# Log decays of the state-space branch from running sums: rows broadcast by DMA and columns subtracted on GpSimd, in place of four matmuls per head group

## The chip, the cores and the metric

One core of one Trainium2 chip runs the whole layer in one program. The metric is device time in microseconds (us), the median of several executions. TensorE does the matmuls, VectorE and ScalarE the elementwise work, GpSimd some elementwise work and, through its own queue, DMA transfers. SyncE issues the weight loads.

## What is computed

One layer of a streaming encoder on 256 positions of width 2048: a state-space branch (64 heads in 8 groups) and a latent attention branch read the same input, are gated, merged and projected, and a retrieval layer follows. The part that matters here is the scan of the state-space branch, where every pair of positions (l, s) with s <= l has a weight, the exponential of the sum of log steps between them:

```python
def segsum_exp(a):
    cs = jnp.cumsum(a, axis=-1)
    diff = cs[..., :, None] - cs[..., None, :]
    n = a.shape[-1]
    mask = jnp.tril(jnp.ones((n, n), dtype=bool))
    return jnp.exp(jnp.where(mask, diff, -jnp.inf))
...
    ad = (dt * a).reshape(b, nc, CHUNK, g, hg).transpose(0, 3, 4, 1, 2)
    decay = segsum_exp(ad)
    cb = jnp.einsum('bclgn,bcsgn->bgcls', cc, bc)
    y_diag = jnp.einsum('bghcls,bcsghp->bclghp', cb[:, :, None] * decay, xdt)
```

The kernel uses chunks of 128 positions instead of 64, which gives the same sums: two blocks of 128 positions (`BLK` = 2), and per head group eight heads (`HG` = 8), so per group the decays are 128 x (2 x 8 x 128) numbers, `mt` in the kernel, with s on the partitions and l along the row.

## The kernel before

The program runs in stages. Every weight unit of 1 MB goes the same way: SyncE loads it into `raw` (four buffers); ScalarE rounds it to its high part `whi` (line 1141, function `hi`); VectorE subtracts to get the low part `wlo` (line 1578, function `lo`); TensorE multiplies with high and low parts (lines 716, 717 and 722 where weights are the stationary operand, 691, 692 and 697 where the activations are). `whi` and `wlo` have two buffers each, so the high part of unit n waits until TensorE is done with unit n-2. Order on each engine is the order in the code; engines meet at semaphores.

The state-space stage goes over the eight head groups, two per loop trip. A group has ten units, u+0 to u+9: four for x (`channel_unit`, into PSUM `ps`), u+4 and u+5 for B and C (16 row chunks each), and u+6 to u+9 for z. Between the units TensorE does the small work of the group:

- after u+2, the transposes of the previous group's gated output `yg` (line 982, `turn_y`), and then `log_decays((0, 1))`; after u+3, `log_decays((2, 3))`. One of these matmuls (line 930) multiplies a strictly lower triangle of ones with `rad`, 128x512, the log steps of four heads spread over an upper triangle; the result in PSUM `aux` is the log decay between all pairs of positions, for four heads of one block.
- after u+6, the transposes of x; after u+7, the three products `cbm` of B and C; after u+9, the output matmuls (lines 973 and 975), which read `mt` and `xdt` and raise `y_done`.

GpSimd makes `rad` (line 2296), then x times step (`xdt`, `xend`) and x times skip weight (lines 2305 to 2311). In the same queue it issues the transfers of the adaLN modulation (`ada2`, line 2268): per group four chunks of two halves, 512 KB each, into two buffers. A half may be issued when VectorE has used the half before it in that buffer. VectorE adds each half up (`ada2` of VectorE, lines 1625 and 1627): chunk 0 before the low part of u+4, chunk 1 between the low parts of u+4 and u+5, chunks 2 and 3 late in the group.

ScalarE takes the exponential of the log decays out of `aux` into `mt` (line 1337), two before the high part of u+5, two behind it. VectorE multiplies `mt` with `cbm` after the low part of u+9 (line 1928).

VectorE's order inside a group is: chunk 0, low part u+4, chunk 1, low part u+5, sixteen convolution operations on x (they read `ps`), low part u+6, convolutions of B and C with low parts u+7 between and u+8, u+9 behind, `cbm` and `mt`, chunks 2 and 3 with the next group's low parts between, then `yg` from `aux`, its product with the gate, and its scaling (line 1953), which the transposes of the next group wait for.

Of the kernel before, what the change touches and what calls it, by code (L numbers as in the profile page):

```python
# [8 lines left out]
F32 = mybir.dt.float32  # L9
# [4 lines left out]
ALU = mybir.AluOpType  # L14
# [4 lines left out]
P = 128  # L19
# [115 lines left out]
def build(nc, a, out, stop="all"):  # L135
    ctx = ExitStack()
    with ctx:
# [32 lines left out]
        st = sm("st", [P, 64])  # L170
        acc = sm("acc", [P, 2, W])
# [27 lines left out]
        ckT_lo = at("ckT_lo", 154 * KB, [P, RC, SEQ], F32R)  # L199
        yT = at("yT", 126 * KB, [P, 2 * DC, SEQ])  # L200
# [54 lines left out]
        rad = at("rad", 182 * KB, [P, 2, 4, P])  # L255
# [285 lines left out]
        ada_rows = nc.dram_tensor("ada_rows", (1, ADA_ALL * W), F32, kind="Internal").ap()  # L541
        x1_kept = nc.dram_tensor("x1_kept", (SEQ, D), F32, kind="Internal").ap()
# [125 lines left out]
        def _(pe):  # L668
# [63 lines left out]
            pe.sem_inc(diff_done, 2)  # L732
# [167 lines left out]
            if on("mla"):  # L900

                pe.wait_ge(adt_ready, 1)
                pe.wait_ge(o_read, 4)
                mm(aux[:, 2, 0:HEADS], strict, adt[:, 0, :], start=True, stop=True)
                mm(aux[:, 2, HEADS:2 * HEADS], upper, adt[:, 1, :], start=True, stop=True).then_inc(cum_ready, 1)
# [12 lines left out]
            if on("ssd"):  # L918
                def ssd_pair(i, first):
                    for g in range(2):  # L920
# [3 lines left out]
                        def log_decays(ks):  # L924

                            for k in ks:
                                pe.wait_ge(rad_ready, grp * 4 + (k + 1))
                                if k >= 2:
                                    pe.wait_ge(decay_exp, grp * 4 + (k - 1))
                                mm(aux[:, 3 - k % 2, :], strict, rad[:, k % 2, :, :].rearrange("p h l -> p (h l)"),  # L930
                                   start=True, stop=True).then_inc(diff_done, 1)

                        for q in range(4):
# [28 lines left out]
                        pe.wait_ge(decay_exp, grp * 4 + 4)  # L962
# [170 lines left out]
        def _(act):  # L1133
# [170 lines left out]
            if on("mla"):  # L1304
# [5 lines left out]
                F(fromst[:, :], aux[:, 2, HEADS:2 * HEADS], ACT.Exp).then_inc(decay_ready, 1)  # L1310
# [17 lines left out]
            if on("ssd"):  # L1328
                def ssd_pair(i, first):
                    for g in range(2):  # L1330
# [25 lines left out]
                        hi(U_SSD, u + 7, i, N_SSD)  # L1356
                        act.wait_ge(conv_done, grp * 6 + 6)
# [211 lines left out]
        def _(dve):  # L1569
# [305 lines left out]
            if on("ssd"):  # L1875
# [3 lines left out]
                def ssd_pair(i, first):  # L1879
                    for g in range(2):  # L1880
# [44 lines left out]
                        for k in range(4):  # L1925
                            dve.wait_ge(decay_exp, grp * 4 + (k + 1))
# [8 lines left out]
                        dve.wait_ge(y_done, grp + 1)  # L1935
# [318 lines left out]
        def _(pool):  # L2254
# [195 lines left out]
```

## Time and profile before

| what | value |
|---|---|
| median of 3 timed runs | 2733.26 us (2732.73 to 2734.89) |
| span of the profiled execution, first to last instruction | 2736.6 us |
| TensorE busy | 2371.4 us, 87% of the span |
| VectorE busy | 2055.5 us, 75% |
| ScalarE busy | 1007.8 us, 37% |
| GpSimd busy | 883.5 us, 32% |
| state-space stage in that execution | about 480 to 1035 us |

The profile page gives busy time per engine over the whole span, an average over stages with different limits; a busy share says nothing about which engine paces a stage. The page names engines PE (TensorE), PEld (its weight loads), DVE (VectorE), ACT (ScalarE), POOL (GpSimd) and SP (SyncE). The page gives the span of the profiled execution and no other time for it.

### The profile page before, as it was taken

The numbers are of one execution on the slowest core, as the hardware profiler recorded it, in microseconds if no ns is written. First come the engines' busy times: TensorE is split into PE (matmuls) and PEld (weight loads), VectorE is DVE, ScalarE is ACT, GpSimd is POOL, SyncE is SP. The second block draws the span as 40 slices with busy tenths as digits, with TensorE's granted clock in tenths as the row PEclk, the third lists the DMA queues.
The fourth block names the chain that finished last, engine by engine and source line by source line (L and its number), as shares of the span: only waits on it lengthen the run. The fifth ranks groups of instructions, "written<-read, shape, count | busy, mean of one in ns | idle before, by whom it ended". The sixth has DMA issues, their size and how long they took to land.

```text
span 2736.6 us, 38178 instructions
## 1 busy us (share of the span) xinstructions
PE 2371.4 (87%) x14404; PEld 1975.2 (72%) x14404; DVE 2055.5 (75%) x2511; ACT 1007.8 (37%) x1436; POOL 883.5 (32%) x745
## 2 busy tenths in 40 slices
PE   3799999999999999999969776666667699999994
PEld 3689999888888889999859766656566664444441
DVE  6777679778888786444575899999999786665577
ACT  2245443344444444433343222227777750000000
POOL 0000011222222220000001466656666554444354
PEclk9799999999999999999989888887777799999997
DMA  9766669566666665555745999999999879999997
GB/s 381 290 216 239 218 236 345 209 216 216 216 215 216 213 212 177 185 185 184 264 181 191 355 410 419 420 403 392 405 407 399 348 259 414 413 414 414 414 412 254
DMA packets 143723, 817.88 MB, mean 299 GB/s; under 512 B 16552, under 2 KB 19232, under 8 KB 69328
## 3 DMA queue, kind: packets, MB, share of 16 engines
q0 software_dynamic: 93200, 477.21, 44.7%
q1 hardware_dynamic: 48480, 335.95, 33.2%
q10 hardware_dynamic: 1888, 2.59, 0.3%
q8 instruction: 106, 1.74, 0.3%
q14 instruction: 49, 0.40, 0.0%
HBM read 811.46 MB, written 4.23 MB: 298 GB/s over the span
## 4 chain that ended last, share of the span: by engine, by line
PE 63%; DVE 25%; issue 4%; DMA 4%; ACT 3%; POOL 1%; ACTq 0%; DVEq 0%; POOLq 0%
PE aux L1122 15%; DVE rrow L2145 12%; PE ps L716 9%; PE ps L717 9%; PE ps L722 9%; PE ps L691 4%; PE ps L692 4%; PE ps L697 3%; DVE rrow_first L2145 2%; DVE ada_acc L1647 1%; PE aux L973 1%; DMA dskip<-in_D_skip 1%; DMA ada_in<-in_p_ada 1%; DMA vden<-in_p_vd 1%; PE aux L930 1%
## 5 line engine op out<-in xcount | busy, mean ns | idle before, releaser
L1578 DVE TENSOR_TENSOR wlo<-raw,whi 128x2048 fp32r<-128x2048 f32 x216 | 497.3, 2303 | 323.0 <-ACT whi L1141 312.8
L1141 ACT ACTIVATE whi<-raw 128x2048 fp32r<-128x2048 f32 x216 | 412.2, 1911 | 685.3 <-PE ps L722 528.0
L2175 DVE SCALAR_TENSOR_TENSOR ps<-vrow,acc,ps 128x1024 f32<-128x1024 f32 x235 | 302.6, 1288 | 176.4 <-DMA vrow<-in_p_vg,acc 156.7
L2354 POOL DMA_INDIRECT rrow<-in_peer_u,acc x222 | 359.8, 1621 | 220.1 <-DVE dots L2145 115.3
L2145 DVE CUSTOM_DVE_ANT_0 rrow<-rrow,h 128x2048 f32<-128x2048 f32 x175 | 391.1, 2289 | 9.1 <-DMA rrow<-in_peer_u,acc 8.6
L716 PE MATMUL ps<-h_hi,whi 128*128 128x256 f32 x1552 | 389.2, 291 | 1.3 <-DVE h_lo L2033 1.3
L717 PE MATMUL ps<-h_lo,whi 128*128 128x256 f32 x1552 | 377.0, 283 | 0.0
L2354 POOL DMA_INDIRECT vrow<-in_p_vg,acc x256 | 252.3, 986 | 255.5 <-DVE ps L2175 173.5
L716 PEld LDWEIGHTS ps<-h_hi,whi 128*128 128x128 f32 x1552 | 297.9, 192 | 16.2 <-issue 14.1
L717 PEld LDWEIGHTS ps<-h_lo,whi 128*128 128x128 f32 x1552 | 298.2, 192 | 5.8 <-issue 5.7
L1064 PE MATMUL aux<-hT,rT 128*128 128x128 f32 x1792 | 235.8, 295 | 72.6 <-ACT rT L1472 71.8
L1064 PEld LDWEIGHTS aux<-hT,rT 128*128 128x128 f32 x1792 | 228.1, 210 | 82.6 <-issue 68.4
L2268 POOL DMA_DIRECT2D ada_in<-in_p_ada x128 | 69.3, 542 | 675.6 <-DVEq L1734 534.3
L1122 PE MATMUL aux<-vden,wt 128*128 128x512 f32 x512 | 241.5, 594 | 0.0
L1627 DVE SCALAR_TENSOR_TENSOR acc<-ada_in,csil,acc 128x512 f32<-128x512 f32 x240 | 184.8, 770 | 37.0 <-DMA ada_in<-in_p_ada 24.2
L722 PE MATMUL ps<-h_hi,wlo 128*128 128x256 f32 x1552 | 202.1, 283 | 0.0
L722 PEld LDWEIGHTS ps<-h_hi,wlo 128*128 128x128 f32 x1552 | 193.3, 192 | 0.0
L1156 ACT ACTIVATE st<-st,con 128x2 f32<-128x2 f32 (+1 forms) x18 | 5.2, 294 | 507.4 <-DVE st L1605 507.1
L1122 PEld LDWEIGHTS aux<-vden,wt 128*128 128x128 f32 x512 | 97.8, 191 | 123.6 <-issue 123.6
L1472 ACT ACTIVATE rT<-ps 128x1024 f32<-128x1024 f32 x112 | 110.8, 1021 | 173.1 <-PE ps L1054 165.7
L1086 PE MATMUL aux<-oh 128*128 128x128 f32 x512 | 87.8, 333 | 93.8 <-ACT oh L1518 87.7
L1054 PE MATMUL ps<-con,rrow 128*128 128x128 f32 x752 | 128.5, 344 | 40.9 <-DMA rrow<-in_peer_u,acc 40.9
(353 smaller groups left out, 4318.9 us busy)
## 6 DMA issues: line engine op xcount, KB each, us to landing
raw<-in_p_in SPq DMA_DIRECT2D x104, 1024.0 KB, 4.9
ada_in<-in_p_ada POOLq DMA_DIRECT2D x128, 512.0 KB
vden<-in_p_vd SPq DMA_DIRECT2D x64, 1024.0 KB
ada_in<-in_p_ada SPq DMA_DIRECT2D x32, 1024.0 KB, 9.2
raw<-in_p_so SPq DMA_DIRECT2D x32, 1024.0 KB, 4.8
raw<-in_p_mo SPq DMA_DIRECT2D x16, 1024.0 KB, 7.1
raw<-in_p_bc SPq DMA_DIRECT2D x16, 1024.0 KB, 7.1
raw<-in_p_mix SPq DMA_DIRECT2D x16, 1024.0 KB, 4.8
```

The lines of the kernel that those rows point to most:

```text
L716: mm(o, wh, x_hi[:, k, :], start=(k == 0 and first), stop=False, skip_group_check=True)
L717: mm(o, wh, x_lo[:, k, :], start=False, stop=False, skip_group_check=True)
L722: last = mm(o, lo[:, kc, c:c + width], x_hi[:, k, :], start=False, stop=(k == klast), skip_group_check=True)
L1054: last = nc.tensor.transpose(ps[:, half, t // 4, (t % 4) * P:(t % 4) * P + P], row_tile(r)[:, c:c + P], ident)
L1064: last = mm(aux[:, 3, j * P:j * P + P], rT[:, kc, :], hT[b][:, kc, :], start=(kc == 0), stop=(kc == DC - 1), skip_group_check=True)
L1122: last = mm(aux[:, 2 * b + n, :], wt_column(b, 2 * u + q), vden[:, u % 4, q, n * W:n * W + W], start=(u == 0 and q == 0), stop=(u == NVU - ...
L1141: F(whi[:, n % 2, :, 0:cols_], raw[:, n % 4, :, 0:cols_], ACT.Copy).then_inc(hi_ready, 1)
L1578: V.tensor_tensor(wlo[:, n % 2, :, 0:cols_], raw[:, n % 4, :, 0:cols_], whi[:, n % 2, :, 0:cols_].bitcast(F32), ALU.subtract).then_inc(lo_ ...
L1627: last = V.scalar_tensor_tensor(acc_, tile[:, kc, :], csil[:, k:k + 1], acc_, ALU.mult, ALU.add)
L2145: last = V.tensor_tensor_reduce(row, row, h2[:, b, :], 1.0, 0.0, ALU.mult, ALU.add, dots[:, k, e:e + 1])
L2175: last = V.scalar_tensor_tensor(o, row, w, o, ALU.mult, ALU.add)
L2354: return G.indirect_dma_start(out=dst, out_offset=None, in_=table, in_offset=bass.IndirectOffsetOnAxis(ap=eid_all[:, r:r + 1], axis=0))
```

## The change

The log decay between s and l is the running sum at l minus the running sum at s. Before the state-space stage, two more matmuls give the running sums of all heads and blocks in both orientations: with positions on partitions (`cum`) and with heads on partitions, 128 rows of 128 sums, which ScalarE copies to `cumrow` and stores once to DRAM (`cum_rows`).

In the stage, `log_decays`, `rad` and their semaphores are gone. GpSimd loads eight rows of `cum_rows`, 1024 numbers, to all 128 partitions of `mt`, once per block; it waits for the previous group's output matmuls first, since they read `mt`. Then it subtracts the column of running sums (`cum`) and takes the minimum with zero, so that the exponential of the unused half does not overflow. ScalarE's exponential works in place on `mt`, once per block; the second one now stands behind the high part of u+7.

```diff
@@ TensorE, group loop
-                        def log_decays(ks):
-
-                            for k in ks:
-                                pe.wait_ge(rad_ready, grp * 4 + (k + 1))
-                                if k >= 2:
-                                    pe.wait_ge(decay_exp, grp * 4 + (k - 1))
-                                mm(aux[:, 3 - k % 2, :], strict, rad[:, k % 2, :, :].rearrange("p h l -> p (h l)"),
-                                   start=True, stop=True).then_inc(diff_done, 1)
...
-                                log_decays((0, 1))
-                            if q == 3:
-                                log_decays((2, 3))
@@ ScalarE, before the state-space stage
+                F(fromst[:, :], aux[:, 2, P + HEADS:P + 2 * HEADS], ACT.Exp)
+                F(cum[:, :], aux[:, 2, P:P + BLK * HEADS], ACT.Copy)
+                F(cumrow[:, :], aux[:, 2, 2 * P:3 * P], ACT.Copy).then_inc(decay_ready, 1)
+                act.wait_ge(decay_ready, 1)
+                nc.scalar.dma_start(cum_rows.rearrange("b (h l) -> (b h) l", l=P), cumrow[:, :]).then_inc(cum_stored, 16)
@@ ScalarE, group loop
-                        def decays(ks):
-                            for k in ks:
-                                act.wait_ge(diff_done, grp * 4 + (k + 3))
-                                F(mt[:, k // 2, 4 * (k % 2):4 * (k % 2) + 4, :].rearrange("p h l -> p (h l)"),
-                                  aux[:, 3 - k % 2, :], ACT.Exp).then_inc(decay_exp, 1)
+                        def decays(b):
+                            act.wait_ge(diff_ready, grp * 2 + (b + 1))
+                            F(mt[:, b, :, :], mt[:, b, :, :], ACT.Exp).then_inc(decay_exp, 1)
...
-                        decays((0, 1))
                         ada2_bias(grp + ADA_SSD)
                         hi(U_SSD, u + 5, i, N_SSD)
-                        decays((2, 3))
+                        decays(0)
                         hi(U_SSD, u + 6, i, N_SSD)
                         for t in range(4):
                             act.wait_ge(conv_done, grp * 6 + (t + 1))
                             F(xc[:, t, :], xc[:, t, :], ACT.Silu).then_inc(silu_done, 1)
                         hi(U_SSD, u + 7, i, N_SSD)
+                        decays(1)
                         act.wait_ge(conv_done, grp * 6 + 6)
                         F(bcT[:, :, :], bcT[:, :, :], ACT.Silu).then_inc(silu_done, 1)
@@ GpSimd, group loop
-                        for k in range(4):
-                            if k == 2:
+                        pool.wait_ge(y_done, grp + 1)
+                        for b in range(BLK):
+                            G.dma_start(mt[:, b, :, :].rearrange("p h l -> p (h l)"),
+                                        cum_rows[b:b + 1, ds(hd * P, HG * P)].broadcast_to([P, HG * P]))\
+                                .then_inc(cum_in, 16)
+                        pool.wait_ge(cum_in, (grp + 1) * 32)
+                        for b in range(BLK):
+                            if b:
                                 ada2(grp + ADA_SSD, 1, True)
-                            pool.wait_ge(diff_done, grp * 4 + (k + 1))
-                            G.tensor_tensor(rad[:, k % 2, :, :], upper.unsqueeze(1).broadcast_to([P, 4, P]),
-                                            adt[:, k // 2, ds(hd + 4 * (k % 2), 4)].unsqueeze(2).broadcast_to([P, 4, P]),
-                                            ALU.mult).then_inc(rad_ready, 1)
+                            S.step(G.tensor_tensor(mt[:, b, :, :], mt[:, b, :, :],
+                                                   cum[:, ds(hd + b * HEADS, HG)].unsqueeze(2).broadcast_to([P, HG, P]),
+                                                   ALU.subtract))
+                            S.wait()
+                            pool.sem_inc(held, 1)
+                            G.tensor_scalar(mt[:, b, :, :], mt[:, b, :, :], 0.0, None, ALU.min).then_inc(diff_ready, 1)
                         ada2(grp + ADA_SSD, 2, True)
```

On TensorE, in the second head group, these rows stand around the transposes of `yg` (L982) before; a unit's last matmuls are the sixteen of L722, and `rad` is the spread log steps:

```order
L716 MATMUL ps<-h_hi,whi 128x256
L717 MATMUL ps<-h_lo,whi 128x256
L722 MATMUL ps<-h_hi,wlo 128x256 x16
L982 MATMUL aux<-con,yg 128x128 x8
L930 MATMUL aux<-rad,con 128x512 x2
L716 MATMUL ps<-h_hi,whi 128x256
L717 MATMUL ps<-h_lo,whi 128x256
```

and after, with the lines of the changed file (L719, L720 and L725 are L716, L717 and L722 of before, L974 the transposes):

```order
L719 MATMUL ps<-h_hi,whi 128x256
L720 MATMUL ps<-h_lo,whi 128x256
L725 MATMUL ps<-h_hi,wlo 128x256 x16
L974 MATMUL aux<-con,yg 128x128 x8
L719 MATMUL ps<-h_hi,whi 128x256
L720 MATMUL ps<-h_lo,whi 128x256
```

The two matmuls of L930 behind the transposes are gone, and unit u+3 follows directly; so are the two behind u+3, where u+4 follows directly.

On GpSimd, in the first group of a loop trip, from the second transfer of modulation chunk 0 to the first of chunk 1, there stand before:

```order
L2268 ISA [waits ada3_used]
L2268 DMA ada_in<-in_p_ada 128x1024
L2295 ISA
L2296 ISA [waits diff_done]
L2296 ISA
L2296 TENSOR_TENSOR rad<-con,adt 128x512
L2295 REGISTER_ALU
L2296 ISA [waits diff_done]
L2296 TENSOR_TENSOR rad<-con,adt 128x512
L2265 REGISTER_ALU
L2268 ISA [waits ada3_used]
L2268 DMA ada_in<-in_p_ada 128x1024
```

and after, from behind that transfer on (L2262 is the transfer of a chunk half, `mt` the decays, `cum` the column sums; the last row is the wait ahead of the first transfer of chunk 1):

```order
L2289 ISA [waits y_done]
L2289 DMA mt<-cum_rows 128x1024
L2289 ISA
L2289 DMA mt<-cum_rows 128x1024
L2292 REGISTER_ALU
L2296 ISA [waits cum_in]
L2296 ISA
L2296 TENSOR_TENSOR mt<-mt,cum 128x1024
L121 ISA
L2301 TENSOR_SCALAR mt<-mt 128x1024 [waits pool_step]
L2259 REGISTER_ALU
L2262 ISA [waits ada3_used]
```

The transfers of chunk 1 now stand behind two broadcasts, a wait for them, a subtraction and a minimum; before they stood behind two products of half the width, whose wait was for matmuls of the group before. The second subtraction and minimum stand between chunk 1 and chunk 2.

On ScalarE the rows before, behind the copies of the transposed `yg` in the second head group, are:

```order
L1337 ACT_TABLE_LOAD
L1337 ACTIVATE mt<-aux 128x512 [waits diff_done] x2
L1257 DMA adarow<-in_b_ada 1x512 [waits row_stored]
L1141 ACTIVATE whi<-raw 128x2048 [waits pe_used,raw_full1]
L1337 ACTIVATE mt<-aux 128x512 [waits diff_done] x2
L1141 ACTIVATE whi<-raw 128x2048 [waits pe_used,raw_full2]
L1355 ACT_TABLE_LOAD
L1355 ACTIVATE xc<-xc 128x256 [waits conv_done] x4
L1141 ACTIVATE whi<-raw 128x2048 [waits pe_used,raw_full3]
L1358 ACTIVATE bcT<-bcT 128x512 [waits conv_done]
```

and after:

```order
L1249 DMA adarow<-in_b_ada 1x512 [waits row_stored]
L1133 ACTIVATE whi<-raw 128x2048 [waits pe_used,raw_full1]
L1332 ACT_TABLE_LOAD
L1332 ACTIVATE mt<-mt 128x1024 [waits diff_ready]
L1133 ACTIVATE whi<-raw 128x2048 [waits pe_used,raw_full2]
L1348 ACT_TABLE_LOAD
L1348 ACTIVATE xc<-xc 128x256 [waits conv_done] x4
L1133 ACTIVATE whi<-raw 128x2048 [waits pe_used,raw_full3]
L1332 ACT_TABLE_LOAD
L1332 ACTIVATE mt<-mt 128x1024 [waits diff_ready]
L1352 ACT_TABLE_LOAD
L1352 ACTIVATE bcT<-bcT 128x512 [waits conv_done]
```

The exponentials are two instead of four. The first stands behind the high part of u+5 (raw_full1), the second behind that of u+7 (raw_full3), between the SiLU of x and that of B and C; two table loads are new.

## Rows read from the trace of the kernel before

**Rows 1.** Waits of TensorE, 540 to 1035 us: total, times, longest.

```profile
PE aux L982 <- DVE yg L1953: 4.0, 7, 0.6
PE ps L691 <- DVE wlo L1578: 0.7, 1, 0.7
```

**Rows 2.** Timeline of TensorE: start, duration, line, operation, count, [idle before <- releaser].

```profile
640.09 1.06 PE L982 MATMUL aux<-con,yg 128*128 128x128 f32 x8 [0.62 <-DVE yg L1953]
...
648.45 1.88 PE L930 MATMUL aux<-rad,con 128*128 128x512 f32 x4
...
650.29 0.28 PE L717 MATMUL ps<-h_lo,whi 128*128 128x256 f32 x1
650.40 0.29 PE L716 MATMUL ps<-h_hi,whi 128*128 128x256 f32 x1
...
661.74 0.50 PE L691 MATMUL ps<-whi,h_hi 128*128 128x512 f32 x1
```

**Rows 3.** Timeline of VectorE, the same group.

```profile
635.76 2.29 DVE L1578 TENSOR_TENSOR wlo<-raw,whi 128x2048 fp32r<-128x2048 f32 x1 [2.78 <-ACT whi L1141]
...
638.93 1.01 DVE L1953 TENSOR_SCALAR yg<-yg,st 128x512 f32<-128x512 f32 x2
...
640.37 2.43 DVE L1627 SCALAR_TENSOR_TENSOR acc<-ada_in,csil,acc 128x512 f32<-128x512 f32 x3
643.04 2.29 DVE L1578 TENSOR_TENSOR wlo<-raw,whi 128x2048 fp32r<-128x2048 f32 x1 [0.23 <-DVE acc L1627]
645.79 2.44 DVE L1627 SCALAR_TENSOR_TENSOR acc<-ada_in,csil,acc 128x512 f32<-128x512 f32 x2 [0.46 <-DMA ada_in<-in_p_ada]
648.95 1.54 DVE L1627 SCALAR_TENSOR_TENSOR acc<-ada_in,csil,acc 128x512 f32<-128x512 f32 x2 [0.72 <-DMA ada_in<-in_p_ada]
650.71 2.29 DVE L1578 TENSOR_TENSOR wlo<-raw,whi 128x2048 fp32r<-128x2048 f32 x1 [0.23 <-ACT whi L1141]
...
659.40 2.28 DVE L1578 TENSOR_TENSOR wlo<-raw,whi 128x2048 fp32r<-128x2048 f32 x1
...
675.80 2.81 DVE L1578 TENSOR_TENSOR wlo<-raw,whi 128x2048 fp32r<-128x2048 f32 x1 [2.45 <-ACT whi L1141]
```

**Rows 4.** Timeline of GpSimd, the same group.

```profile
624.74 0.53 POOL L2268 DMA_DIRECT2D ada_in<-in_p_ada  x1 [2.18 <-DVEq L1734]
...
641.85 0.60 POOL L2268 DMA_DIRECT2D ada_in<-in_p_ada  x1 [13.48 <-DVEq L1734]
643.52 0.53 POOL L2268 DMA_DIRECT2D ada_in<-in_p_ada  x1 [1.07 <-DVEq L1734]
644.06 3.62 POOL L2296 TENSOR_TENSOR rad<-con,adt 128x512 f32<-128x512 f32 x2
...
675.41 1.04 POOL L2308 TENSOR_TENSOR xend<-xdt,toend 128x512 f32<-128x512 f32 x1 [0.16 <-POOL xdt L2305]
```

**Rows 5.** Timeline of ScalarE, the same group.

```profile
642.98 1.28 ACT L1337 ACT_TABLE_LOAD   x1
...
668.59 0.63 ACT L1358 ACTIVATE bcT<-bcT 128x512 f32<-128x512 f32 x1 [4.79 <-DVE bcT L1903]
```

**Rows 6.** DMA issues of the page: KB each, median us from issue to landing.

```profile
raw<-in_p_in SPq DMA_DIRECT2D x104, 1024.0 KB, 4.9
```

**Rows 7.** Line 2327: three row broadcasts of 1024 KB issued by GpSimd, later stage.

```profile
L2327 POOL DMA_DIRECT2D adabc<-ada_rows x3: 527/527/527, 1320.6 to 1358.6; - x3
...
DMA to landing us min/median/max: 4.5/13.1/17.3
```

**Rows 8.** Lines 2341 and 2350, GpSimd with one input: ns min/median/max, first and last start.

```profile
L2341 POOL TENSOR_SCALAR adabc<-adabc x1: 6616/6616/6616, 1376.0 to 1376.0; 128x2048 f32<-128x2048 f32 x1
L2350 POOL TENSOR_SCALAR keysT<-con,acc x10: 602/620/960, 2159.5 to 2691.8; 128x128 f32<-128x128 f32 x10
```

**Rows 9.** Timeline of VectorE around the 6616 ns of rows 8.

```profile
1375.04 2.29 DVE L1578 TENSOR_TENSOR wlo<-raw,whi 128x2048 fp32r<-128x2048 f32 x1 [3.15 <-ACT whi L1141]
1380.48 2.51 DVE L1578 TENSOR_TENSOR wlo<-raw,whi 128x2048 fp32r<-128x2048 f32 x1 [3.15 <-ACT whi L1141]
```

**Rows 10.** Busy time by stretch with the granted clock (PEclk), and TensorE's gap ahead.

```profile
483.71 1.62 PE L788 MATMUL aux<-acc,con 128*1 128x512 f32 x2 [1.92 <-DVE acc L1627]
...
core 0: us, PE busy (x) PEld busy (x) DVE busy (x) ACT busy (x) POOL busy (x), PEclk, DMA share, GB/s
484.25:487.66 3.41, 3.41 (x14) 2.41 (x13) 3.41 (x4) 0.00 (x0) 2.94 (x4) 0.54 0.65 232
```

More of the change, by code:

```diff
@@ L170, in build @@
         st = sm("st", [P, 64])
+        cum = sm("cum", [P, BLK * HEADS])
         acc = sm("acc", [P, 2, W])
@@ L199, in build @@
         ckT_lo = at("ckT_lo", 154 * KB, [P, RC, SEQ], F32R)
+        cumrow = at("cumrow", 142 * KB, [BLK * HEADS, P])
         yT = at("yT", 126 * KB, [P, 2 * DC, SEQ])
@@ L254, in build @@
         yg = at("yg", 178 * KB, [P, BLK, W])
-        rad = at("rad", 182 * KB, [P, 2, 4, P])
         mt = at("mt", 186 * KB, [P, BLK, HG, P])
@@ L462, in build @@
         xskip_ready = sem("xskip_ready")
-        rad_ready = sem("rad_ready")
+        cum_stored, cum_before = c_in, 16
+        cum_in = sem("cum_in")
+        diff_ready = sem("diff_ready")
         cb_done = sem("cb_done")
         cb_read = sem("cb_read")
-        diff_done = sem("diff_done")
         decay_exp = sem("decay_exp")
@@ L541, in build @@
         ada_rows = nc.dram_tensor("ada_rows", (1, ADA_ALL * W), F32, kind="Internal").ap()
+        cum_rows = nc.dram_tensor("cum_rows", (BLK, HEADS * P), F32, kind="Internal").ap()
         x1_kept = nc.dram_tensor("x1_kept", (SEQ, D), F32, kind="Internal").ap()
@@ L731, in _ @@
             pe.sem_inc(pe_used, 2)
-            pe.sem_inc(diff_done, 2)
+            pe.sem_inc(y_done, 1)
             pe.sem_inc(acc_summed, 2)
@@ L903, in _ @@
                 pe.wait_ge(o_read, 4)
+                steps_in = adt[:, :, :].rearrange("p b h -> p (b h)")
                 mm(aux[:, 2, 0:HEADS], strict, adt[:, 0, :], start=True, stop=True)
-                mm(aux[:, 2, HEADS:2 * HEADS], upper, adt[:, 1, :], start=True, stop=True).then_inc(cum_ready, 1)
+                mm(aux[:, 2, P:P + BLK * HEADS], upper, steps_in, start=True, stop=True)
+                mm(aux[:, 2, 2 * P:3 * P], steps_in, upper, start=True, stop=True).then_inc(cum_ready, 1)
                 pe.wait_ge(row_ready, ADA_MLA + 1)
@@ L961, in ssd_pair @@
                         pe.wait_ge(silu_done, grp * 5 + 5)
-                        pe.wait_ge(decay_exp, grp * 4 + 4)
                         for k, (s, l) in enumerate(((0, 0), (1, 1), (0, 1))):
@@ L1309, in _ @@
                 F(toend[:, :], aux[:, 2, 0:HEADS], ACT.Exp)
-                F(fromst[:, :], aux[:, 2, HEADS:2 * HEADS], ACT.Exp).then_inc(decay_ready, 1)
+                F(fromst[:, :], aux[:, 2, P + HEADS:P + 2 * HEADS], ACT.Exp)
[3 more added lines that the diff above has]
+                nc.scalar.dma_start(cum_rows.rearrange("b (h l) -> (b h) l", l=P), cumrow[:, :]).then_inc(cum_stored, 16)
                 for s in range(4):
@@ L1925, in ssd_pair @@
                         for k in range(4):
-                            dve.wait_ge(decay_exp, grp * 4 + (k + 1))
+                            dve.wait_ge(decay_exp, grp * 2 + (k // 2 + 1))
                             m = mt[:, k // 2, 4 * (k % 2):4 * (k % 2) + 4, :]
@@ L1933, in ssd_pair @@
                         lo(U_SSD, u + 11, i, N_SSD)
-                        dve.wait_ge(y_done, grp + 1)
+                        dve.wait_ge(y_done, grp + 2)
                         dve.wait_ge(xskip_ready, grp + 1)
@@ L2281, in _ @@
                 pool.wait_ge(decay_ready, 1)
+                pool.wait_ge(cum_stored, cum_before + 16)
                 pool.wait_ge(params_in, 16 * 17)
@@ L2285, in _ @@
                 with pool.Fori(0, 4) as i:
-                    S.enter(i, 4)
+                    S.enter(i, 8)
                     for g in range(2):
```

## The prediction

> **What bounds the kernel now.** Only the state-space stage (480 to 1035 us, eight head groups of about 68.6 us) contains what the change touches, so I read the other stages no further. First view: whom TensorE waits for in that stage [rows 1]. From the second group on it shows 4.0 us in seven waits for VectorE's `yg` and one of 0.7 for VectorE's `wlo`, and nothing else: TensorE looks like the bound, with almost no idle time.
>
> Second view: TensorE's timeline in the group from 621 to 690 us, at the two places where it takes something from VectorE. At the `yg` transposes it waited 0.62 us [rows 2]. At unit u+6 the matmuls (L691) start at 661.74 [rows 2]. VectorE's low part for that unit starts at 659.40 and takes 2.28, so ends at 661.68 [rows 3]. TensorE starts 0.06 after it. No wait is booked there, because TensorE's own previous unit ended at the same moment. So from the transposes to u+6 two chains of equal length run side by side, and only one of them contains the removed matmuls.
>
> Third view: VectorE in that stretch [rows 3]. The scaling of `yg` ends at 639.94 (638.93 + 1.01); then come modulation chunk 0, the low part of u+4 (643.04), chunk 1 in two halves (645.79 and 648.95), the low part of u+5 (650.71), sixteen convolution operations that read PSUM, and the low part of u+6 (659.40). Its waits in it are 0.23, 0.46, 0.72 and 0.23: it is busy all the way, 21.7 us from `yg` to u+6.
>
> **What is removed.** Four matmuls per group. A pair takes TensorE from 648.45 to 650.29, and the next regular matmul follows 0.11 later: 1.84 - 0.11 = 1.73 us [rows 2]. Two pairs are 3.46 a group, 27.7 in eight. Both pairs lie between the transposes and u+6, where VectorE needs its 21.7 us anyway. TensorE will get to u+6 3.46 us earlier and wait. What VectorE itself gains there is small: the `rad` products of GpSimd (644.06, two in 3.62) fall away, and with them the 2.44 that chunk 1's first half took instead of 1.54, as in its second half [rows 3, 4]. That is 0.9 a group: -7 us in all is the most if the new work cost VectorE nothing.
>
> **What is added, and hidden.** Once: two copies and a 64 KB store on ScalarE, and a wider matmul, before the output projection of the attention; under a microsecond, beside long matmul work. On ScalarE per group: two exponentials of 1024 instead of four of 512, and the second now stands between two SiLUs, so two more table loads of 1.28. With the exponential that is 3.6 us, ahead of a SiLU for which ScalarE waits 4.79 us [rows 5]. I take nothing for it; if that cover were gone, the high part of u+8 would be late next. TensorE's wait for the exponentials before the `cbm` matmuls goes away, but nothing was waited for there.
>
> **What is added, and not hidden: GpSimd's queue.** After the chunk-0 transfers (the second issued at 624.74 [rows 4]) GpSimd issues two 512 KB row broadcasts into `mt`, waits for both, and then does for each half a subtraction and a minimum on 128x1024; the transfers of chunk 1, which VectorE needs at once, stand between the halves.
>
> *Landing.* The chunk-1 half issued at 643.52 was usable at 648.95, 5.4 later [rows 3, 4], so the one of 624.74 is through at about 630. A weight tile of 1024 KB lands in 4.9 [rows 6], 2.4 per 512 KB, so the broadcasts land at 635. Bounds: a 1024 KB broadcast elsewhere took 4.5 at least and 13.1 at the median [rows 7]; from 626.9 that is 631.4 or 640.
>
> *Subtraction.* 128x512 alone takes 1.04 [rows 4], so 2.1 for 1024.
>
> *Minimum.* One input, 128x1024; no such row. 128x128 takes 0.60 at least, 128x2048 took 6.62 [rows 8]. In the latter, VectorE's low part held GpSimd up until 1377.3, and the next one (1380.48) took 2.51 instead of 2.29, so was itself held until 1380.7 [rows 9]. So 3.4 us of real reading for 2048, 1.7 for 1024, which I take; bounds 0.6 and 3.3.
>
> *Do the two engines hold each other up?* At 675.41 GpSimd runs a product for 1.04. VectorE's low part starts at 675.80 and takes 2.81, against 2.29 [rows 3, 4]: it began to move when GpSimd was done (676.45). And the `rad` pair took 3.62 instead of 2.08, its first one started inside the low part of 643.04. So one waits for the whole of the other. The Trainium skill, SBUF — State Buffer, "Who interferes with whom", states that as a rule: the port pair that both use is an exclusive lock for a whole instruction, and a VectorE instruction with two SBUF inputs takes it against a GpSimd one that reads SBUF. The trace agrees (2.81 against 2.29). It speaks against this change, since low parts and modulation chunks all have two SBUF inputs.
>
> **The walk through one group** (times of before, then after):
> 1. Subtraction 635.0 to 637.1. The low part of u+3 wants 635.76, runs 637.0 to 639.2: +1.2. The minimum waits for it and runs 639.2 to 640.9. The scaling of `yg`, wanted at 640.1, waits for that: 640.9 to 641.9, **+2.0** at the transposes (no row shows a scaling beside GpSimd; if it doesn't wait, +1.2).
> 2. Chunk 0 ends at 644.8. Its buffers free the chunk-1 transfers: first half usable at 647.8, second issued at 645.5. GpSimd's second subtraction waits for the low part of u+4 (to 647.3) and runs to 649.3; chunk 1, wanted at 647.8, waits 1.5. Its first operation runs to 650.1, the second minimum takes 650.1 to 651.8, the second operation waits 1.7. Second half to 654.1; low part of u+5 from 654.3 instead of 650.71: **+3.6**, of which 1.6 is new in this step.
> 3. The convolutions read PSUM and go on unhindered; 8.7 later comes u+6, 3.6 later than before. Behind it TensorE has its own work up to the next transposes, unchanged.
>
> So +3.6 a group in seven groups; the first has no transposes ahead, only step 2: 1.6. Together 7 x 3.6 + 1.6 = 26.8.
>
> **The clock.** TensorE now idles about 2.6 us at the transposes and 5 before u+6 (21.7 + 1.6 = 23.3 of VectorE's against 18.2 of its own). Before, a gap of 1.92 at 481.79 was followed by a stretch in which the granted clock was 0.54, that is mostly the 1.2 GHz level [rows 10]: 3.41 x 0.46 = 1.6 us lost. The 0.6 gaps had no such thing behind them. Behind the transposes such a loss falls into the coming idle time; behind u+6 it lies on the path. Bounds 0 and 8 x 1.6 = 12.8; I take it in half the groups: 6.
>
> **Sum:** 26.8 + 6 = +33. The profiled execution's span is 2736.6; the page gives no other time for it, and the median of the timed runs, 2733.26, is 3.3 less. +33 on the median: **2766 us**.
>
> **The rivals.**
> - *TensorE sets the pace, the rest is hidden*: -27.7, 2706. For it: busy TensorE. Against: u+6 starts 0.06 after VectorE's hand-over. Chance 0.04.
> - *VectorE's chain sets the pace, but GpSimd's new work does not hold it up*: the 0.9 comes back, up to -7, 2726; with a small hold-up about zero. The point at which it decides: hold-ups below 0.9 a group (an early landing at 631.4, where the subtraction falls into VectorE's 2.78 us wait before 635.76, and a minimum of 0.6). Faster 0.08, unchanged 0.08. The Trainium skill, GPSIMD Engine Reference, section 4.1, says that one-input operations run on GpSimd at roughly line rate; as an estimate from that page the minimum would take 0.9, each of the two 0.8 less, and the whole come out near +20 (16 minima, 13 us less). The 6.62 for 2048 speaks against it [rows 8].
> - *Held up by the landing itself*: with 640, GpSimd works on its first half until about 645 and issues the chunk-1 transfers 2 to 3 us late, on top of the locks: 5 to 6 a group, +45, 2778. Chance 0.18, with a minimum near 3.3 in it.
>
> **Chances and range.** My forecast (slower by 8 to 45) 0.62. 0.2%, 5.5 us, is about what a measurement of this kernel can tell from no change. Faster 0.12, same 0.08, slower 0.80. The range leaves out the faster cases and the far end of the late landing: 2737 to 2788 (early landing and short minimum below, 3.3 minimum or late landing above).
>
> **What would show it.** Right: TensorE's wait at the transposes 2 to 3 us, and a new wait for `wlo` of 3 to 5 at u+5 and u+6; low parts and chunk operations of 3 to 4 us beside GpSimd's subtractions; minima of 1.7 alone. Wrong: hardly any wait for `wlo`, a subtraction that overlaps an unstretched low part, or a granted clock at its full level throughout (that last would take away only the 6). The forecast fails first in two places: where the broadcasts land, and how long a minimum takes.

## The result and the profile after

The changed kernel takes 2758.40 us (median of 4 runs, 2754.77 to 2763.99) against 2732.99 (2732.59 to 2734.89) beside it: ratio 1.0087, 95% interval 1.0075 to 1.0099. It is slower by 25 us. A longer series later gave 2758.03 (6 runs) against 2737.01 (11 runs, 2732.40 to 2742.32): 1.0073, interval 1.0059 to 1.0088, 21 us. The forecast was 2766.

The profiled execution has a span of 2762.3 us, 25.7 more than before. First TensorE's waits in the state-space stage (480 to 1065 us), as total, times and longest; compare [rows 1]:

```profile
PE ps L694 <- DVE wlo L1572: 20.8, 8, 2.7
PE aux L974 <- DVE yg L1947: 7.9, 7, 1.9
PE ps L719 <- DVE wlo L1572: 7.6, 7, 1.5
```

TensorE now waits 2.1 to 2.7 us in every group at u+6 for `wlo`, where only one wait was booked before, and up to 1.5 at u+5. Next TensorE's timeline at u+6 of the third group, then the same stretch with the granted clock; compare [rows 2] and [rows 10]:

```profile
672.75 0.80 PE L694 MATMUL ps<-whi,h_hi 128*128 128x512 f32 x1 [2.67 <-DVE wlo L1572]
673.35 0.63 PE L695 MATMUL ps<-whi,h_lo 128*128 128x512 f32 x1
...
678.89 0.41 PE L694 MATMUL ps<-whi,h_hi 128*128 128x512 f32 x1
```

```profile
core 0: us, PE busy (x) PEld busy (x) DVE busy (x) ACT busy (x) POOL busy (x), PEclk, DMA share, GB/s
672.75:679.13 6.38, 6.38 (x15) 4.99 (x16) 5.51 (x9) 3.62 (x3) 0.00 (x0) 0.52 0.62 185
```

Two losses stand in one place: the wait of 2.67, and behind it matmuls of 0.63 instead of 0.39 to 0.41, at a granted clock of 0.52, so almost all of it at the 1.2 GHz level. This group shows the longest such stretch of the eight and loses 2.9 us by it; five others lose 1.5 to 1.6, and two nothing.

VectorE in the same group, from the low part of u+3 to that of u+6; compare [rows 3]:

```profile
644.91 3.24 DVE L1572 TENSOR_TENSOR wlo<-raw,whi 128x2048 fp32r<-128x2048 f32 x1 [3.40 <-ACT whi L1133]
...
648.85 1.01 DVE L1947 TENSOR_SCALAR yg<-yg,st 128x512 f32<-128x512 f32 x2
649.77 1.29 DVE L1619 TENSOR_SCALAR acc<-ada_in,csil 128x512 f32<-128x512 f32 x1
...
656.37 3.43 DVE L1621 SCALAR_TENSOR_TENSOR acc<-ada_in,csil,acc 128x512 f32<-128x512 f32 x2 [0.32 <-DMA ada_in<-in_p_ada]
659.95 1.54 DVE L1621 SCALAR_TENSOR_TENSOR acc<-ada_in,csil,acc 128x512 f32<-128x512 f32 x2 [0.15 <-DVE acc L1621]
661.72 2.29 DVE L1572 TENSOR_TENSOR wlo<-raw,whi 128x2048 fp32r<-128x2048 f32 x1 [0.23 <-DVE acc L1621]
...
670.41 2.28 DVE L1572 TENSOR_TENSOR wlo<-raw,whi 128x2048 fp32r<-128x2048 f32 x1
```

And GpSimd beside it; compare [rows 4]:

```profile
633.91 1.11 POOL L2289 DMA_DIRECT2D mt<-cum_rows  x2
644.11 1.89 POOL L2296 TENSOR_TENSOR mt<-mt,cum 128x1024 f32<-128x1024 f32 x1 [9.08 <-DMA mt<-cum_rows]
646.20 4.58 POOL L2301 TENSOR_SCALAR mt<-mt 128x1024 f32<-128x1024 f32 x1 [0.20 <-POOL mt L2296]
652.57 0.63 POOL L2262 DMA_DIRECT2D ada_in<-in_p_ada  x1 [1.80 <-DVEq L1728]
...
654.79 3.02 POOL L2296 TENSOR_TENSOR mt<-mt,cum 128x1024 f32<-128x1024 f32 x1
658.01 2.97 POOL L2301 TENSOR_SCALAR mt<-mt 128x1024 f32<-128x1024 f32 x1 [0.20 <-POOL mt L2296]
```

The low part of u+3 meets the subtraction and takes 3.24 instead of 2.29; the first half of chunk 1 meets the second subtraction and minimum and takes 3.43, against 2.44 beside a `rad` product and 1.54 undisturbed before [rows 3]. The low part of u+6 ends at 672.69, and TensorE starts 0.06 later.

**Where the time went.** In the second profile of the changed kernel (span 2754.0, 17.4 over before) the output matmuls of the first group start at 548.73, those of the eighth at 1047.73; before, at 547.77 and 1029.44. So 17.3 us arise in seven groups, 2.47 each (71.28 against 68.81). The group splits at two events, the transposes of `yg` and the start of the low part of u+6. The table has means over the seven groups behind the first, from the start times in each trace. The fourth column counts the groups, of all eight, in which the stretch from the start of the low part of u+6 to the transposes of x took over 9 us instead of 7.9, which is the lower clock.

| kernel | output matmuls to transposes | transposes to low part u+6 | groups with the lower clock in u+6 | mean group |
|---|---|---|---|---|
| before | 23.56 | 19.40 | 0 | 68.81 |
| changed, two profiles | 24.12, 24.14 | 20.00, 20.14 | 6, 6 | 71.28, 71.28 |
| log-decay matmuls cut to one column | 23.56 | 19.17 | 2 | 69.05 |
| and without `rad` | 23.56 | 19.00 | 2 | 68.67 |
| changed, no minimum | 24.08 | 19.24 | 4 | 70.09 |
| changed, no subtraction, no minimum | 23.56 | 18.87 | 2 | 68.73 |
| changed, dummy matmuls | 24.59 | 20.48 | 0 | 70.91 |
| arithmetic on ScalarE | 23.56 | 19.25 | 3 | 69.13 |
| the same, chunks 1 to 3 moved | 29.11 | 17.51 | 0 | 72.49 |
| before, chunks 1 to 3 moved | 28.96 | 19.21 | 0 | 74.05 |
| on ScalarE, chunk 1 moved | 23.56 | 17.50 | 0 | 66.92 |
| before, chunk 1 moved | 23.57 | 19.21 | 0 | 68.63 |
| changed, chunk 1 moved | 24.58 | 17.76 | 0 | 68.20 |

In the first profile 2.47 is 0.56 at the transposes, 0.60 behind them, and 1.31 of clock (9.2 us in five of the seven groups). Nothing is left over.

### The profile page after: what moved, and what is told of

Its sections match the earlier page's. It is cut to its first block, busy times and chain, and to the rows that moved or that the text cites. A ratio compares the mean times of both kernels' runs of the same rounds, so it can differ in the third digit from the quotient of the medians.

```text
span 2762.3 us, 38042 instructions
## 1 busy us (share of the span) xinstructions
PE 2362.7 (86%) x14342; PEld 1977.2 (72%) x14342; DVE 2059.3 (75%) x2511; ACT 1031.2 (37%) x1438; POOL 934.0 (34%) x761
## 4 chain that ended last, share of the span: by engine, by line
PE 57%; DVE 27%; issue 5%; DMA 5%; ACT 4%; POOL 1%; DVEq 0%; ACTq 0%; POOLq 0%
PE aux L1114 15%; DVE rrow L2139 11%; PE ps L719 7%; PE ps L720 7%; PE ps L725 7%; PE ps L694 4%; PE ps L695 4%; PE ps L700 4%; DVE acc L1621 3%; DVE rrow_first L2139 2%; DVE wlo L1572 1%; DMA ada_in<-in_p_ada 1%; ACT whi L1133 1%; DMA dskip<-in_D_skip 1%; DMA vden<-in_p_vd 1%
## 5 line engine op out<-in xcount | busy, mean ns | idle before, releaser
L719 PE MATMUL ps<-h_hi,whi 128*128 128x256 f32 x1552 | 386.0, 289 | 7.8 <-DVE wlo L1572 7.6
L720 PE MATMUL ps<-h_lo,whi 128*128 128x256 f32 x1552 | 378.9, 284 | 0.0
L719 PEld LDWEIGHTS ps<-h_hi,whi 128*128 128x128 f32 x1552 | 299.4, 193 | 19.7 <-issue 9.7
L720 PEld LDWEIGHTS ps<-h_lo,whi 128*128 128x128 f32 x1552 | 299.7, 193 | 2.0 <-issue 1.9
L2262 POOL DMA_DIRECT2D ada_in<-in_p_ada x128 | 70.0, 547 | 579.1 <-DVEq L1728 432.2
L1621 DVE SCALAR_TENSOR_TENSOR acc<-ada_in,csil,acc 128x512 f32<-128x512 f32 x240 | 192.9, 804 | 31.1 <-DMA ada_in<-in_p_ada 18.1
L725 PE MATMUL ps<-h_hi,wlo 128*128 128x256 f32 x1552 | 202.1, 283 | 0.0
L725 PEld LDWEIGHTS ps<-h_hi,wlo 128*128 128x128 f32 x1552 | 193.3, 192 | 0.0
L694 PE MATMUL ps<-whi,h_hi 128*128 128x512 f32 x320 | 140.7, 440 | 44.2 <-ACT whi L1133 23.3
```

The costliest lines, as they stand in the source:

```text
L694: mm(outs[b], x_hi[:, k, t], hi[:, kc, 0:width], start=(k == 0), stop=False)
L719: mm(o, wh, x_hi[:, k, :], start=(k == 0 and first), stop=False, skip_group_check=True)
L720: mm(o, wh, x_lo[:, k, :], start=False, stop=False, skip_group_check=True)
L725: last = mm(o, lo[:, kc, c:c + width], x_hi[:, k, :], start=False, stop=(k == klast), skip_group_check=True)
L1621: last = V.scalar_tensor_tensor(acc_, tile[:, kc, :], csil[:, k:k + 1], acc_, ALU.mult, ALU.add)
```

## Experiments

**Removal alone.** Are the removed matmuls worth anything by themselves?

```diff
 # the kernel before, log_decays
-mm(aux[:, 3 - k % 2, :], strict, rad[:, k % 2, :, :]..., start=True, stop=True)
+mm(aux[:, 3 - k % 2, 0:1], strict, rad[:, k % 2, 0, 0:1], start=True, stop=True)
 # second kernel, GpSimd: also
-G.tensor_tensor(rad[:, k % 2, :, :], upper..., adt..., ALU.mult).then_inc(rad_ready, 1)
+pool.sem_inc(rad_ready, 1)
```

> The kernel before, with its four log-decay matmuls per group cut to one output column each (512 before); their waits and GpSimd's products stay. It leaves the log decays out of the output. VectorE theory: TensorE reaches u+6 about 3.4 us early and waits there for wlo; the group stays at 68.6 to 68.9 us; -2 to +10 us (the new idle time may cost clock). Rival, TensorE sets the pace: about -27 us.

Measured: 2739.66 against 2736.81, ratio 1.0005 (0.9994 to 1.0016), as the VectorE theory had it.

> As the run without log-decay matmuls, and GpSimd's four products per group left out too (the exponentials then read what the bank happens to hold, scaled by 0.01). VectorE theory: at most the 0.9 us per group that the products held up chunk 1, so -7 to +6 us against before, the upper end if the idle time in front of u+6 costs 1.6 us of clock per group. Rival, TensorE sets the pace: -27 us.

Measured: 2741.03 against 2736.81, 1.0014 (1.0003 to 1.0025), also as expected. TensorE's waits in the first of the two kernels (columns as above):

```profile
PE ps L691 <- DVE wlo L1578: 15.6, 8, 2.6
PE aux L982 <- DVE yg L1953: 4.5, 8, 0.6
```

Most of the matmuls' 3.46 us a group is gone from TensorE, and 15.6 / 8 = 1.95 comes back as a new wait at u+6, whose low part starts hardly earlier after the transposes (19.17 against 19.40): VectorE needs nearly as long by itself. What little is won there, two groups with the lower clock take back. By itself the removal is worth nothing.

**Minimum and subtraction taken away.**

```diff
 # the changed kernel, GpSimd, per block; first kernel
 S.step(G.tensor_tensor(mt[:, b, :, :], ..., ALU.subtract))
-G.tensor_scalar(mt[:, b, :, :], mt[:, b, :, :], 0.0, None, ALU.min).then_inc(diff_ready, 1)
 # second kernel
-S.step(G.tensor_tensor(mt[:, b, :, :], ..., ALU.subtract))
-G.tensor_scalar(...)
+pool.sem_inc(diff_ready, 1)
```

> The changed kernel without its minimum (the exponential is scaled by 0.01 so that it stays finite; the output isn't the reference's). Lock theory: the minimum holds VectorE for about 0.9 us of its 2.8, the subtraction for up to 1.9, so a group gets 0.3 to 0.8 us shorter: 3 to 8 us below the changed kernel, 17 to 22 above before. If the delay came from where the rows land: no difference from the changed kernel.

Measured: 2750.35 against 2736.81, 1.0042 (1.0028 to 1.0056): 8 us below the changed kernel, as the lock theory had it, and 14 above before, less than its 17 to 22.

> The changed kernel with its row broadcasts, but with neither subtraction nor minimum (the exponential takes the bare rows). Lock theory: no hold-up on VectorE is left, only the lower clock: within 0 to +13 us of before. Rival, the landing of the broadcasts or their share of the DMA holds up chunk 1: as slow as the changed kernel, +20 to +25.

Measured: 2741.33 against 2736.81, 1.0013 (1.0003 to 1.0023). The broadcasts with the removal cost what the removal alone costs, as the lock theory had it; the rival of the landing falls, since with them in place the transposes come at 23.56 as before. By the table the minimum is worth about 0.8 to 0.9 a group behind the transposes (20.00 and 20.14 against 19.24), the subtraction 24.08 - 23.56 + 19.24 - 18.87 = 0.89, together 1.7; the `rad` products and log decays had held up 19.40 - 18.87 = 0.5 of it before.

**Filling the idle time.** Does TensorE's waiting lower its clock, and is the clock part of the loss?

```diff
 # the changed kernel, TensorE, where log_decays stood
+def filler():
+    for k in range(2):
+        mm(aux[:, 3 - k, :], strict, con[:, 0:W], start=True, stop=True)
```

> The changed kernel plus four dummy fp32 matmuls of 512 columns per group at the two places where the log decays stood; their results are read by nobody. More work, no change of the waits of VectorE and GpSimd. Theory: the idle time in front of u+6 is what lowers the clock there in six of eight groups, and the dummies fill it without lengthening the group, since VectorE paces it: 5 to 10 us below the changed kernel. Rival, the clock has nothing to do with the idle time: as slow as the changed kernel; rival, TensorE sets the pace: 27 us slower than it.

Measured: 2750.98 against 2738.93, 1.0049 (1.0034 to 1.0063), 7 us below the changed kernel's 2758.03 by the medians. Two pairs of dummies in TensorE's timeline of one group:

```profile
642.36 1.06 PE L982 MATMUL aux<-con,yg 128*128 128x128 f32 x8 [2.00 <-DVE yg L1955]
643.26 3.49 PE L932 MATMUL aux<-con 128*128 128x512 f32 x4
...
652.41 1.88 PE L932 MATMUL aux<-con 128*128 128x512 f32 x4
```

At u+6 the waits have shrunk (3.6 us in five waits in all), and the lower clock is gone there in all eight groups. More work made the kernel faster, and the idle time ahead of u+6 is what had lowered the clock behind it.

It gave back less than the clock's 8 to 11 us, because the low part of u+6 came later after the output matmuls (45.07 against 44.12 to 44.29). Part of this is the lower clock in another place. The pair behind the wait of 2.00 takes 3.49 instead of 1.88, at a granted clock of 0.52, and so does the first pair of two more groups (3.47 each). In these three groups TensorE itself becomes the later one at u+6. VectorE and TensorE in the group shown:

```profile
654.56 2.29 DVE L1580 TENSOR_TENSOR wlo<-raw,whi 128x2048 fp32r<-128x2048 f32 x1 [1.52 <-ACT whi L1141]
...
663.26 2.28 DVE L1580 TENSOR_TENSOR wlo<-raw,whi 128x2048 fp32r<-128x2048 f32 x1
```

```profile
665.64 0.45 PE L694 MATMUL ps<-whi,h_hi 128*128 128x512 f32 x1
```

VectorE waits 1.52 for `whi` of u+5, so for TensorE, and TensorE starts u+6 0.10 behind the low part, with no wait booked. The stretch behind the transposes takes 20.90 in these groups, against 19.60 in the one group with as late a transpose whose first pair took 1.88: 1.3 us each, 3.9 in all. The rest of the difference, about 0.2 to 0.4 a group, comes from where the subtraction falls; why it fell less well in this run isn't settled.

**GpSimd's arithmetic on ScalarE.**

```diff
 # the changed kernel, ScalarE, per block; GpSimd keeps only its transfers
-act.wait_ge(diff_ready, grp * 2 + (b + 1))
-F(mt[:, b, :, :], mt[:, b, :, :], ACT.Exp).then_inc(decay_exp, 1)
+act.wait_ge(cum_in, grp * 32 + 32)
+for h in range(HG):
+    last = F(mt[:, b, h, :], mt[:, b, h, :], ACT.Relu, scale=-1.0, bias=cum[:, ds(..., 1)])
+...
+F(mt[:, b, :, :], mt[:, b, :, :], ACT.Exp, scale=-1.0).then_inc(decay_exp, 1)
```

> The changed kernel with GpSimd's arithmetic moved to ScalarE: per head a Relu of (column minus row), then one exponential of its negative; GpSimd only issues the transfers. The same result by other operations. Theory: no lock is left, as in the run without subtraction and minimum: 0 to +10 us of before, and about 15 below the changed kernel, if ScalarE's some 5 us per group stay in its idle time. Rival, ScalarE becomes late with the high parts: slower than the changed kernel.

Measured: 2744.19 against 2738.93, 1.0020 (1.0007 to 1.0034), as expected. The hold-up is gone (23.56 and 19.25), 14 us are won over the changed kernel, and VectorE's chain without any disturbance is still as long as before: to gain, the chain itself has to become shorter.

**Shortening the chain: first try.** Chunk 1 leaves the stretch between the transposes and u+6, and chunks 2 and 3 go one low part back with it. GpSimd issues the transfers of its third pair later to match, behind `xend`.

```diff
 # VectorE
 lo(u + 4)
-ada2(slab, 1, True, g)
 lo(u + 5)
...
 lo(u + 8)
+ada2(slab, 1, True, g)
 lo(u + 9)
...
-ada2(slab, 2, True, g)
 lo(u + 10)
-ada2(slab, 3, True, g)
+ada2(slab, 2, True, g)
 lo(u + 11)
+ada2(slab, 3, True, g)
```

> The kernel with the arithmetic on ScalarE, and VectorE's modulation chunk 1 moved from in front of the low part of u+5 to behind that of u+8, the chunks 2 and 3 each behind one more low part. VectorE then needs about 16 us from the scaling of yg to u+6, TensorE without the log-decay matmuls 18.2, so TensorE paces this stretch. Theory: what the removal is worth shows at last: -10 to -27 us against before. Rival, the work moved is only late in another place, or the chip's clock takes it back: -5 to +10.

Measured: 2764.39 against 2738.93, 1.0103 (1.0086 to 1.0120).

> The kernel before with the same move of VectorE's chunks (and GpSimd's third pair of transfers behind its last product). VectorE gets some 5 us shorter from yg to u+6, but TensorE's own work there, log-decay matmuls included, is 21.65 us, as long as before. Theory of two equal chains: -5 to +2 us. Rival, VectorE alone set the pace: -15 or more.

Measured: 2780.42 against 2738.93, 1.0149 (1.0131 to 1.0166). Both expectations missed. TensorE's waits in the second of the two, and in the first VectorE at the end of a group:

```profile
PE aux L788 <- DVE acc L1627: 25.7, 8, 3.8
PE aux L982 <- DVE yg L1953: 4.0, 7, 0.6
```

```profile
697.94 1.54 DVE L1626 SCALAR_TENSOR_TENSOR acc<-ada_in,csil,acc 128x512 f32<-128x512 f32 x2 [1.14 <-DMA ada_in<-in_p_ada]
700.58 1.54 DVE L1626 SCALAR_TENSOR_TENSOR acc<-ada_in,csil,acc 128x512 f32<-128x512 f32 x2 [1.10 <-DMA ada_in<-in_p_ada]
702.53 0.69 DVE L1937 TENSOR_TENSOR yg<-aux,fromst 128x512 f32<-128x512 f32 x1 [0.41 <-DVE acc L1626]
```

Behind the low part of u+11, chunk 3 stands in front of the `yg` operations and is waited for by the column sums of the modulation (`aux<-acc`). The transposes come at 29 instead of 23.6. Yet the stretch at issue did become shorter: 17.51 without the log-decay matmuls, 19.21 with them.

**Second try: chunk 1 alone**, in front of the low part of u+8; chunks 2 and 3 stay.

```diff
 # VectorE
 lo(u + 4)
-ada2(slab, 1, True, g)
 lo(u + 5)
...
+ada2(slab, 1, True, g)
 lo(u + 8)
```

> The kernel with the arithmetic on ScalarE; of VectorE's work only modulation chunk 1 moves, from in front of the low part of u+5 to in front of that of u+8, where VectorE waits 2.5 us for whi and then 4.0; chunks 2 and 3 and the transposes stay where they were. Theory: in the run with all three chunks moved the stretch from the transposes to u+6 fell from 19.1 to 17.5 us, and what it lost (transposes 4.6 us later) came from chunk 3 alone; so now 1.6 us a group comes back, and up to 1.6 of clock: 10 to 25 us below the run on ScalarE, -4 to -18 against before. Rival, the chunk's new place delays the low part of u+8 or the last chunks: no gain, 0 to +15.

Measured: 2721.46 (5 runs, 2720.25 to 2727.12) against 2736.46, 0.9949 (0.9936 to 0.9962): faster than before by 0.51%, which is 14 us, as expected.

> The kernel before with chunk 1 alone moved in the same way. Theory of two equal chains: TensorE's own 21.65 us from the transposes to u+6, log-decay matmuls included, set the same pace as before: -4 to +3 us. Rival, VectorE alone set the pace: -10 or more.

Measured: 2734.13 against 2736.46, 0.9994 (0.9984 to 1.0003): no change, as the theory of two equal chains had it.

> The changed kernel with chunk 1 alone moved in the same way. Theory: the second block's subtraction and minimum then meet only low parts; what is left of the hold-up is the 0.5 us at the transposes and under 1 us at the low parts, and 1.6 us a group is won: 10 to 20 us below the changed kernel, +5 to +15 against before. Rival, the minimum's hold on the low parts is the whole delay: as slow as the changed kernel.

Measured: 2733.99 against 2736.46, 0.9988 (0.9979 to 0.9996), 24 us below the changed kernel's 2758.03 and better than expected. TensorE's waits at u+6 in the first of the three; in the second there is none; and VectorE in the second, between the transposes and u+6:

```profile
PE ps L694 <- DVE wlo L1577: 12.1, 8, 1.6
PE aux L974 <- DVE yg L1952: 4.5, 8, 0.6
```

```profile
643.88 2.29 DVE L1578 TENSOR_TENSOR wlo<-raw,whi 128x2048 fp32r<-128x2048 f32 x1 [0.23 <-DVE acc L1627]
651.43 2.29 DVE L1578 TENSOR_TENSOR wlo<-raw,whi 128x2048 fp32r<-128x2048 f32 x1 [5.25 <-ACT whi L1141]
```

This settles the two equal chains. In the kernel before with chunk 1 moved, VectorE waits 5.25 us for `whi` of u+5, so for TensorE, and the stretch stays at 19.21. Without the log-decay matmuls, chunk 1 unmoved, it is 18.87 at best. Only with both shortened does it fall, to 17.50, and no group has the lower clock. On the changed kernel the move makes up for GpSimd's hold-up, although the transposes come later than without it (24.58 against 24.12 and 24.14).

**The set-up stage.**

> The changed kernel once more, unedited, beside a longer series of the kernel before. In the set-up stage (0 to 155 us), whose code no run here edits, the granted clock was 0.80 in some profiles and 0.87 in others, which is worth about 6 us; the longer series of the kernel before reach from 2732 to 2745. Theory: that is variation of the executions, so the difference is 18 to 24 us rather than 25, and groups 1 to 7 take 71 to 72 us on average. Rival, the change itself slows the set-up stage: 25 us again, and 0.80 in that stage.

Measured: 2758.03 against 2737.01, 21 us, and groups of 71.28, as expected. Busy time and granted clock (the third number from the right) of 0 to 155 us in the two profiles of the changed kernel, the first one first:

```profile
0.00:155.00 155.00, 97.03 (x427) 86.04 (x428) 109.14 (x117) 38.77 (x46) 2.52 (x8) 0.80 0.82 319
```

```profile
0.00:155.00 155.00, 94.37 (x486) 83.42 (x486) 113.49 (x125) 46.09 (x61) 2.51 (x8) 0.87 0.85 332
```

The first profile lost 6.6 us there (one matmul of this stage came at 154.46, before the change at 147.85) and the second nothing (147.16). Two kernels made from the one before, whose set-up no edit touches, show both: 0.80 with the log decays cut, 0.87 with chunk 1 moved. So it varies by execution and doesn't belong to the change.

## Why the prediction was right, and what it mis-sized

- **What bounds the stage: right.** In the changed kernel VectorE's chain from the scaling of `yg` to u+6 sets the pace in all eight groups; TensorE starts 0.05 to 0.06 behind its low part. Before, the two chains were as equal as the prediction read them in one group: in three of the seven groups TensorE started 0.10 to 0.11 behind, at the 19.2 that it needs with chunk 1 out of VectorE's way. The removed 27.7 us were worth nothing on their own (1.0005), and the cap of 7 on VectorE's own gain held: 0.4 a group, spent on clock.
- **Landing at 635: right.** The second group's output matmuls start at 625.63 and the next subtraction at 644.11, so 18.5 behind; the forecast was the same distance, 635 for matmuls that start at 616.5 (547.77 + 68.72). Over the groups it is 15.9 to 20.6. The late landing didn't come, and the chunk-1 transfers were issued on VectorE's word, as the row at 652.57 shows.
- **Subtraction 2.1 alone:** measured 1.89. Its hold on the low part of u+3, +1.2 forecast, is 0.95 in the row at 644.91.
- **The term that was mis-sized is the hold-up, above all the minimum's lock.** The prediction took 1.7 us for it, in which VectorE is held, "bounds 0.6 and 3.3". The instruction is longer, 2.77 alone, but it holds VectorE for 0.9 of them only: halving the 3.4 read at 2048 columns was the error (last section). At the transposes the minimum costs 0.04 to 0.06 (24.12 and 24.14 against 24.08) instead of 0.8. The subtraction costs less there too, 0.52 (24.08 against 23.56) instead of 1.2: in the first profile it meets the low part of u+3, as in the row at 644.91, in three of the seven groups and not in all. So the transposes came +0.56 later instead of +2.0, and the low part of u+6 +1.15 to 1.3 instead of +3.6. In seven groups that is 8 to 9 us instead of 25.2, the largest term of the sum.
- **The Trainium skill, GPSIMD Engine Reference, section 4.1**, has one-input operations at roughly line rate, by which the prediction put the whole near +20 and gave this a rival's place. The duration disagrees (2.77 for 1024 columns against 1.89 of the two-input subtraction). The hold agrees with the 0.9 estimated from that page at 1024 columns, but not at 2048, where it is 3.5 (last section). The rival's sum is near the measured one, 17.3 in the seven groups, but with other parts: less hold-up and more clock.
- **The clock: right in kind, too small.** 6 us were taken, half the groups at 1.6. It was six groups of eight, 9.7 to 10.8 us with the first group's 1.6. It lay behind u+6, as forecast, and the dummy matmuls took it away there.
- **The signs:** the low parts and chunk operations of 3 to 4 us came (3.24 and 3.43), and the waits for `wlo` at u+5 and u+6 are 3.6 a group together, within the 3 to 5. The wait at the transposes is 0.6 to 1.9 and not 2 to 3, and the minima are 2.77 alone and not 1.7.
- **The sum:** +33 had about 18 too much of hold-up and 4 to 5 too little of clock, which leaves +19. The second profile is +17.4. In the first, +25.7, the 6.6 us of the set-up stage come on top, for which the prediction has no term. That 2766 came within 8 us of 2758 is in part luck: two errors had opposite signs, and a variation that doesn't belong to the change was added.

## What to carry to other kernels

An engine that is busy without a gap isn't necessarily the one to relieve: look whether its next start coincides with another engine's hand-over. Where two chains of equal length meet, shortening one gives nothing, and the idle time can cost TensorE's clock on top; here only both together gave 14 us. When moving work out of a chain, check what waits for it at its new place: by the ratios the same idea cost 28 us with three chunks (1.0103) and won 14 with one (0.9949).

## What the hardware showed that was not expected

**A one-input GpSimd operation lets VectorE go 1.9 us before its own end.** GpSimd's minima in three groups, and VectorE's low parts that start inside them (2.29 when alone):

```profile
575.30 2.77 POOL L2301 TENSOR_SCALAR mt<-mt 128x1024 f32<-128x1024 f32 x1 [0.21 <-POOL mt L2296]
...
789.69 2.77 POOL L2301 TENSOR_SCALAR mt<-mt 128x1024 f32<-128x1024 f32 x1 [0.20 <-POOL mt L2296]
...
930.27 2.77 POOL L2301 TENSOR_SCALAR mt<-mt 128x1024 f32<-128x1024 f32 x1 [0.20 <-POOL mt L2296]
```

```profile
575.49 2.99 DVE L1572 TENSOR_TENSOR wlo<-raw,whi 128x2048 fp32r<-128x2048 f32 x1 [3.39 <-ACT whi L1133]
...
790.35 2.51 DVE L1572 TENSOR_TENSOR wlo<-raw,whi 128x2048 fp32r<-128x2048 f32 x1 [3.47 <-ACT whi L1133]
...
931.52 2.29 DVE L1572 TENSOR_TENSOR wlo<-raw,whi 128x2048 fp32r<-128x2048 f32 x1 [3.47 <-ACT whi L1133]
```

The first low part starts 0.19 behind the minimum and is held 0.70, the second 0.66 behind and held 0.22, the third 1.25 behind and not at all. The first two are free 0.88 to 0.89 after the minimum's start, and the third fits that, while the minimum shows 2.77: its last 1.9 us hold nobody up.

The share that holds isn't fixed. In the second profile of the changed kernel the one-input operation on 2048 columns, from which the prediction took its 3.4, runs without a delay of its own, and a low part starts inside it:

```profile
1395.86 5.38 POOL L2344 TENSOR_SCALAR adabc<-adabc 128x2048 f32<-128x2048 f32 x1 [18.47 <-DMA adabc<-ada_rows]
```

```profile
1398.75 2.90 DVE L1572 TENSOR_TENSOR wlo<-raw,whi 128x2048 fp32r<-128x2048 f32 x1 [3.15 <-ACT whi L1133]
```

The low part is held 0.61, so VectorE is free 3.50 after the start and again 1.9 before the end. The rows of before give the same 1.9 [rows 8, 9]: the operation ends at 1382.6, and VectorE was free at 1380.7. So the prediction read 3.4 rightly, but half the columns leave 0.9 of hold and not 1.7. Whether GpSimd is still at work in the last 1.9 us, no run here shows.

The Trainium skill, SBUF — State Buffer, "Who interferes with whom", says that the pair is held for the whole instruction. For the subtraction the rows fit that (in the row at 644.91 VectorE is free 0.14 before its end), for the one-input operations they don't.

**The scaling of `yg` can be held too**, which no row of before showed. Beside a subtraction that ended at 863.69 and a minimum that began at 863.90, its two operations took 2.39 instead of 1.01:

```profile
862.83 2.39 DVE L1947 TENSOR_SCALAR yg<-yg,st 128x512 f32<-128x512 f32 x2
```

```profile
861.04 2.65 POOL L2296 TENSOR_TENSOR mt<-mt,cum 128x1024 f32<-128x1024 f32 x1 [8.97 <-DMA mt<-cum_rows]
863.90 2.77 POOL L2301 TENSOR_SCALAR mt<-mt 128x1024 f32<-128x1024 f32 x1 [0.21 <-POOL mt L2296]
```

The transposes of this group come at 24.93, but the stretch behind them is 19.60 instead of some 20.4, so the group as a whole loses no more than others.

**Waits of the same length cost the clock in some groups and not in others.** The kernel without subtraction and minimum waits 2.6 to 2.7 us at u+6 in every group and lost the clock in two of eight; the changed one, with more waits ahead of it, in six; with 1.5 us none. What else decides was not settled.
